# The first two mixer units of layer 2 on g times the residual sum, with two extra columns

## The edit

Norm 1 gets the treatment of norm 0. `vh` and `vl` become pairs; the second pair lies where `kstage`, `otok`, `mem_kT` and `mem_v` are. During the down projection ACT makes `vh[1]` and DVE `vl[1]`, tile by tile as the residual sums appear; before the first of them ACT waits for `y_blank`, a wait that stood ahead of the norm until now. `first_two_units` takes `vh[1]`, `vl[1]` with 322 columns: two products of k = 0 ahead of the last sums, the others behind them, the spread within k = 1. The filler matmuls are gone. After the norm DVE corrects the four tiles (`first_projections`: four linked steps for each, into `zfix`), and ACT's `z_copy` reads `zfix` for tiles 0 to 3. `rscale` is now also made at norm 1, by ACT, behind the high part of the z unit 2, which moves there, as the low part of this unit moves into DVE's norm.

Tile 4 goes to bank 6. Tiles 5, 6 and 7 go to the banks of tiles 0, 1 and 2 and wait for their copies. The slots of units 1 and 2 both come behind unit 2 (`beside`). The first memory-key transposes of layer 2 also wait for `z_cp` of tile 4. The loads of the first half of the layer-2 memory move on POOL from layer 1 to behind z unit 1.

The diff, cut to its core:

```diff
+def beside(l, i):
+    if l == 1 and i < 3:
+        return SLOTS[1] + SLOTS[2] if i == 2 else []
+    return SLOTS.get(i, [])
...
+        v_at = (mix_at + 8 * KD * T, kstage_at)
+        zfix = at("zfix", [P, 4, T], F32, mix_at + 4 * KD * T)
-        MEAN = (ps[:, BUSY, FOLD:FOLD + T], ps[:, 0, 0:T], ps[:, 3, 0:T])
+        MEAN = (ps[:, BUSY, FOLD:FOLD + T], ps[:, BUSY, FOLD:FOLD + T], ps[:, 3, 0:T])
...
+            if (l, q) == (1, 4):
+                return 6
...
+                if l == 1:
+                    pool.wait_ge(unit_done, UNIT_OF[("z", 1, 1)] + 1)
+                    load_mem_k(1, 0)
+                    load_mem_v(1, 0)
...
-                if l == 0:
-                    pool.wait_ge(tr_mm, e0 + EVENT_NO[("wink", 0, 0)] + 1)
-                    load_mem_k(1, 0)
-                    pool.wait_ge(pv_mm, j0 + 4)
-                    load_mem_v(1, 0)
...
+                if l == 1 and f < 4:
+                    act.wait_ge(zfixed, f + 1)
+                    src = zfix[:, f, :]
...
-                    hi(n + AHEAD)
+                    if l == 1 and i == 0:
+                        hi(n + 1 + AHEAD)
+                    elif l == 0 or i > 1:
+                        hi(n + AHEAD)
...
+                    if i == 3:
+                        act.wait_ge(y_blank, 16 * ROUNDS * NE // 2)
+                        v_columns(1)
+                    v_high(1, 2 * (i // 3) - 2)
+                    v_high(1, 2 * (i // 3) - 1)
-            act.wait_ge(y_blank, 16 * ROUNDS * NE // 2)
...
+            def first_projections(f):
+                t = zfix[:, f, :]
+                bank = out_bank(1, OUT_NO[("z", f)])
+                wait_out(dve, 1, ("z", f))
+                link(dve.tensor_copy(fix[:, f, :], ps[:, bank, T:TV]))
+                link(dve.scalar_tensor_tensor(t, stats[1][:, MU, :], fix[:, f, 0:1], ps[:, bank, 0:T], ALU.mult, ALU.add))
+                link(dve.tensor_tensor(t, t, rscale[1], ALU.mult))
+                dve.tensor_scalar(t, t, fix[:, f, 1:2], None, ALU.add).then_inc(zfixed, 1)
...
+                    if l == 1 and i < 2:
+                        if i == 1:
+                            lo(UNIT_OF[u] + AHEAD)
+                        for f in (2 * i, 2 * i + 1):
+                            first_projections(f)
+                        continue
...
+                if l == 1 and e == EVENTS[0]:
+                    pe.wait_ge(z_cp, 38 + 5)
...
+                if l == 1 and q == 4:
+                    pe.wait_ge(rscale_done, 2)
+                    return
-                kind, f = OUTS[q - 5 if q in MEM_LAST else q - 3]
+                kind, f = OUTS[q - 5 if q in MEM_LAST or l == 1 and q < 8 else q - 3]
...
+                pe.wait_ge(resid, KD + KD - 2)
+                pe.wait_ge(v_lo, KD + 1 + 2)
+                projection(0, 1)
+                projection(0, 2)
+                last_sums(1)
+                projection(0, 0)
+                projection(0, 3)
+                for k in range(1, KD):
+                    pe.wait_ge(v_lo, KD + 1 + k + 2)
                     for q in range(4):
+                        last = projection(k, q)
+                        if k == 1 and q == 1:
+                            spread(1)
```

More of the change, by code:

```diff
@@ L329, in build_trunk @@
         kvtok = take("kvtok", [P, 2, 3, P])
+        kstage_at = place["at"]
         kstage = take("kstage", [P, 4, 2, 256])
@@ L513, in build_trunk @@
         fixed = sem("fixed")
+        zfixed = sem("zfixed")
         xh_done = sem("xh_done")
@@ L1098, in layer_norm @@
                 act.activation(stats[L % 2][:, MU, :], MEAN[L], ACT.Copy).then_inc(mean_cp, 1)
-                if L == 0:
-                    hi(UNIT_OF[("fg", 0, 0)] + AHEAD)
-                    act.wait_ge(rstd_mm, 1)
-                    act.activation(by_fold(rscale), rstd, ACT.Copy, scale=float(D)).then_inc(rscale_done, 1)
+                if split:
+                    hi(UNIT_OF[("fg", 0, 0) if L == 0 else ("z", 1, 0)] + AHEAD)
+                    act.wait_ge(rstd_mm, L + 1)
+                    act.activation(by_fold(rscale[L]), rstd, ACT.Copy, scale=float(D)).then_inc(rscale_done, 1)
                 def rounded(f):
@@ L1137, in mixer @@
                         memory()
-                    for work in SLOTS.get(i, ()):
+                    for work in beside(l, i):
                         if work[0] == "pv" and JOBS[work[1]][0] == "smem":
@@ L1515, in layer_norm @@
                 centre_late(L, OWN_TILES[0])
-                dve.wait_ge(rscale_done if L == 0 else rstd_mm, L + 1)
+                dve.wait_ge(rscale_done if vec is not None else rstd_mm, L + 1)
                 sq = sq_dense
@@ L1542, in layer_norm @@
                         low_part(1)
-                    if f == 2 and L == 0:
-                        v_low(KD - 1)
+                    if f == 2:
+                        v_low(L, KD - 1)
                     if f >= 4:
                         low_part(f - 2)
-                    if f == 5 and L == 0:
-                        lo(UNIT_OF[("fg", 0, 0)] + AHEAD)
+                    if f == 5:
+                        lo(UNIT_OF[("fg", 0, 0) if L == 0 else ("z", 1, 0)] + AHEAD)
                     if f < 2:
@@ L1670, in _ @@
                     shift_ahead(1, 3 + 2 * part)
+                if i == 4:
+                    v_low_columns(1)
+                if p >= 1 and part == 1:
+                    v_low(1, 2 * p - 2)
+                    v_low(1, 2 * p - 1)
                 if part == 2:
@@ L2159, in first_two_units, with projection @@
                 parts = [weights(n), weights(n + 1)]
-                for k in range(KD):
-                    pe.wait_ge(xl_done, KD + k + 1)
-                    for q in range(4):
-                        wh, wl = parts[q // 2]
-                        c = slice(256 * k + 128 * (q % 2), 256 * k + 128 * (q % 2) + 128)
-                        if k == 0 and q < 3:
-                            free_bank(1, q)
-                        last = product(ps[:, out_bank(1, q), 0:T], wh[:, c], wl[:, c], xh[:, k, :], xl[:, k, :],
-                                       k == 0, k == KD - 1)
+                def projection(k, q):
+                    wh, wl = parts[q // 2]
+                    c = slice(256 * k + 128 * (q % 2), 256 * k + 128 * (q % 2) + 128)
+                    return product(ps[:, out_bank(1, q), 0:TV], wh[:, c], wl[:, c], vh[1][:, k, :], vl[1][:, k, :],
+                                   k == 0, k == KD - 1)
+                pe.wait_ge(resid, KD + KD - 2)
[7 more added lines that the diff above has]
+                    pe.wait_ge(v_lo, KD + 1 + k + 2)
+                    for q in range(4):
+                        last = projection(k, q)
+                        if k == 1 and q == 1:
+                            spread(1)
                         if k == KD - 1:
@@ L2240, in mixer @@
                         memory()
-                    for work in SLOTS.get(i, ()) if i != BETWEEN_TILES else ():
+                    for work in beside(l, i) if i != BETWEEN_TILES else ():
                         if work[0] == "pv":
```

86 lines of the change are left out of this document (47 added, 39 removed).

## What the kernel has to compute

```
for l in range(DEPTH):
    z = x @ w_in[l]   -> q, k, v, conv h/B/C, mem q, three gates
    A: sliding-window attention with sinks
    B: short gated convolution
    M: cross-attention into 256 memory tokens (softmax(qm . km) @ vm)
    m = sig(ga)*(A @ p_attn) + sig(gc)*(B @ p_conv) + sig(gm)*(M @ p_mem)
    x = LayerNorm(ALPHA*x + m @ w_o)  * ln1_g + ln1_b
    x = LayerNorm(ALPHA*x + ffn(x))   * ln2_g + ln2_b
        # ffn: dense SwiGLU in layer 1, top-2-of-8 experts in layer 2
```

## Baseline

| | us |
|---|---|
| median of 3 runs | 1553.41 (1552.87 to 1554.34) |
| the profiled execution | 1552.14 |
| its span, first to last instruction | 1550.4 |
| TensorE busy | 1520.2 |
| VectorE busy | 1123.1 |
| ScalarE busy | 927.2 |
| GpSimd busy | 146.7 |

### One profiled run, no edit

One profiled execution on the slowest core, in us unless ns is written; L12 is line 12 of the kernel. 1 busy time (PEld: TensorE's weight loads), 2 busy tenths in 40 slices (PEclk: granted clock), 3 DMA queues, 4 the chain that ended last, 5 costly groups with the idle time before them and its releaser, 6 DMA issues.

```text
span 1550.4 us, 22897 instructions
## 1 busy us (share of the span) xinstructions
PE 1520.2 (98%) x9065; PEld 1345.9 (87%) x9065; DVE 1123.1 (72%) x1044; ACT 927.2 (60%) x974; POOL 146.7 (9%) x182
## 2 busy tenths in 40 slices
PE   8999999999999999999899999999999999999996
PEld 7999999999999899999588888888888888888785
DVE  5546658844443536558698888888888888889987
ACT  5445445533333644544677777777777777777775
POOL 3203003300002103002230000000000000020000
PEclk9999999999999999999999999999999999999998
DMA  9845534695444346332799999999999999999981
GB/s 317 275 134 183 163 121 145 243 360 161 131 150 157 110 150 183 110 111 81 272 391 389 395 390 357 386 382 389 369 353 380 388 386 369 356 384 380 389 297 61
DMA packets 226425, 416.62 MB, mean 269 GB/s; under 512 B 8592, under 2 KB 110368, under 8 KB 224752
## 3 DMA queue, kind: packets, MB, share of 16 engines
q1 hardware_dynamic: 217712, 383.28, 70.2%
q0 software_dynamic: 8608, 31.89, 5.7%
HBM read 393.99 MB, written 23.11 MB: 269 GB/s over the span
## 4 chain that ended last, share of the span: by engine, by line
PE 95%; DVE 2%; ACT 1%; DMA 0%; issue 0%; POOL 0%; SPq 0%; DVEq 0%; POOLq 0%; ACTq 0%
PE ps L1908 13%; PE ps L1910 13%; PE ps L1909 13%; PE ps L2441 11%; PE ps L2443 11%; PE ps L2442 10%; PE ps L2425 5%; PE ps L2427 5%; PE ps L2426 5%; PE ps L2452 1%; PE ps L2004 1%; PE ps L1975 1%; PE ps L1943 0%; PE ps L1945 0%; PE ps L1944 0%; PE ps L2032 0%
## 5 line engine op out<-in xcount | busy, mean ns | idle before, releaser
L1310 DVE TENSOR_TENSOR low<-raw,high 128x2048 fp32r<-128x2048 f32 x264 | 603.8, 2291 | 88.2 <-ACT high L939 86.8
L939 ACT ACTIVATE high<-raw 128x2048 fp32r<-128x2048 f32 x264 | 505.9, 1919 | 199.8 <-PE ps L2443 126.8
L1320 DVE TENSOR_TENSOR low<-raw,high 128x2048 fp32r<-128x2048 f32 (+1 forms) x91 | 206.7, 2274 | 195.7 <-ACT high L932 195.6
L1908 PE MATMUL ps<-xh,high 128*128 128x320 f32 x1056 | 331.8, 314 | 4.3 <-DVE xl L1533 2.7
L1909 PE MATMUL ps<-xh,low 128*128 128x320 f32 x1056 | 327.0, 310 | 0.0
L1910 PE MATMUL ps<-xl,high 128*128 128x320 f32 x1056 | 326.9, 310 | 0.0
L2441 PE MATMUL ps<-high,xeh 128*128 128x512 f32 (+1 forms) x768 | 291.8, 380 | 2.7 <-ACT row_f L1239 2.5
L2443 PE MATMUL ps<-high,xel 128*128 128x512 f32 (+1 forms) x768 | 288.7, 376 | 0.0
L2442 PE MATMUL ps<-low,xeh 128*128 128x512 f32 (+1 forms) x768 | 287.5, 374 | 0.0
L932 ACT ACTIVATE high<-raw 128x2048 fp32r<-128x2048 f32 (+1 forms) x91 | 172.2, 1892 | 144.1 <-PE ps L1910 120.4
L1908 PEld LDWEIGHTS ps<-xh,high 128*128 128x128 f32 x1056 | 199.3, 189 | 10.9 <-issue 9.5
(11 more groups left out here) (388 smaller groups left out, 1664.8 us busy)
## 6 DMA issues: line engine op xcount, KB each, us to landing
raw<-in_exp_w_gate_dram SPq DMA_DIRECT2D x88, 1024.0 KB, 7.7
raw<-in_exp_w_up_dram SPq DMA_DIRECT2D x88, 1024.0 KB, 7.7
raw<-in_exp_w_down_dram SPq DMA_DIRECT2D x88, 1024.0 KB, 7.1
raw<-in_w_in_dram SPq DMA_DIRECT2D x37, 1024.0 KB, 5.3
ybuf<-zeros POOLq DMA_DIRECT2D x12, 1024.0 KB, 19.7
raw<-in_ffn_w_gate_dram SPq DMA_DIRECT2D x11, 1024.0 KB, 5.4
raw<-in_ffn_w_up_dram SPq DMA_DIRECT2D x11, 1024.0 KB, 6.5
raw<-in_w_o_dram SPq DMA_DIRECT2D x8, 1024.0 KB, 5.1
```

The lines of the kernel that those rows point to most:

```text
L939: act.activation(high[(N_DENSE + m) % HI_RING][:, :], raw_moe[s][:, :], ACT.Copy).then_inc(hi_done, 1)
L1310: dve.tensor_tensor(low_moe[s][:, :], raw_moe[s][:, :], high[(N_DENSE + m) % HI_RING][:, :].bitcast(F32), ALU.subtract).then_inc(lo_done, 1)
L1320: dve.tensor_tensor(low[n % RING][:, cols], raw[n % RING][:, cols], high[n % HI_RING][:, cols].bitcast(F32), ALU.subtract).then_inc(lo_don ...
L1908: pe.matmul(out, wh, ah, start=first, stop=False)
```

## Forecast, written ahead of the run

TensorE, busy for 98% of the span, was taken as the bound. New waits outweighed the norm's gain by 4.9 us: profiled 1552.14 became 1557.0, plus 1.27 to the median 1558.3; range 1555.2 to 1560.3.

## Timing with the edit

Change in run time: +0.19%.

The changed kernel takes 1556.12 us (median of 22 runs, 1554.39 to 1557.79) beside 1552.86 for the kernel before (22 runs): a ratio of 1.0019, 95% interval 1.0012 to 1.0025, so 3.3 us by the medians. Timed again beside the experiments it took 1556.65 against 1553.39, ratio 1.0016 [1.0007, 1.0025]. It is slower. Whether by more than the 0.2% that the prediction drew as its line isn't decided: 3.3 us is 0.21% of the median, the ratios are just under the line, and a part of their intervals lies beyond it. The forecast was 1558.3, 2.2 us more.

What follows compares the result with a forecast made beforehand.

Steps and rivals of the forecast that it cites:

- The gain at the norm: First two z units of layer 2: priced from norm 0, they end 5.3 us earlier, at T = 521.63.
- The chain on DVE and ACT: After T, end of the first two z units: corrections, copies and weight parts put unit 4 at T + 29.8.
- The waits: TensorE in layer 2: 1.8 us at tile 5, 5.9 at the memory-key transposes, 1.8 at the probabilities.
- The clock term: Unit 3 of layer 2: the clock drops behind the 5.9 us wait and costs 1.4 us.
- The memory loads: Layer-2 key load issued behind z unit 1: expected to land in 9 to 12 us, cost taken as 0.
- The local sum: Start of unit 4 in layer 2: 551.4 in place of 546.50, so 4.9 us later.
- The other sum, by parts: Same stretch: −5.3 and −0.4, plus waits of 1.8, 5.9, 1.8 and 1.4 of clock loss, 5.2 us.
- the last step: Whole kernel: profiled 1552.14 becomes 1557.0, and the median, 1.27 above the profile, becomes 1558.3.
- the cover of norm 0 holds here too: Rival behind norm 1: corrections and copies done before TensorE needs them, no wait, 1547.7 us; 8%.
- DVE comes free earlier: Rival behind norm 1: DVE reaches tile 0 at T, not T + 2.7; +2.2 us, 1555.6; 15%.
- The clock stays low: Rival: unit 3 wholly at half speed, or a second drop behind the third wait; +6.3 us, 1559.7; 8%.
- The key load is the last: Rival: all transfers in one line, keys landing at T + 20, cost about 3; +8 us, 1561; 3%.

Runs made afterwards that it cites:

- e6: Changed kernel with 9 plain-fp32 matmuls into an unread bank on TensorE ahead of the second wait; +5.4 us against the kernel before, ratio 1.0031.
- e1: Changed kernel with the correction of tiles 0 to 3 cut to its multiplication by 1/sigma; +0.7 us against the kernel before, ratio 1.0000.
- e3: Kernel before with only the later slots and memory loads of the change, norm 1 as before; +2.4 us against the kernel before, ratio 1.0017.
- e4: Changed kernel with tiles 4 and 5 in banks 6 and 7, copies, corrections and keys' turn reordered; −7.0 and −8.0 us against the kernel before.
- e7: Changed kernel with tile 5 in bank 7 and the keys' turn also waiting for its copy; +3.1 us against the kernel before, ratio 1.0017.
- e5: Changed kernel with 34 plain-fp32 matmuls into an unread bank on TensorE ahead of the second wait; +11.3 us against the kernel before, ratio 1.0074.

## Looking back

### Why the prediction was right, and where it was off

The mechanism was right. That the number lands inside the range is in part luck: 1556.12 lies 0.9 us above its lower end.

**The gain at the norm** was put at 5.3 from norm 0. From the last sums to the end of the two units it is 15.97 us (forecast 15.91), and with the 0.89 of the two early products the gain against the same profile is 22.12 − 15.97 − 0.89 = 5.26. Right for that profile, 6.1 and 7.1 against the two later ones.

**The chain on DVE and ACT** was right step by step. Counted from T, forecast and trace: DVE free 2.7 and 2.65; tiles 0 and 1 fixed 6.1 and 5.85; low part of unit 3 8.3 and 8.05; copy of tile 3 12.7 and 12.5; high part of unit 4 14.6 and 14.5; first exponential 18.3 and 18.1; keys' copy done 21.0 and 20.85; probabilities turned 26.8 and 26.6; unit 4 29.8 and 29.6. The sizes came from norm 0 and from the same steps in the kernel before, and the step that no row showed, a tensor-scalar on 320 columns, took 0.39 where I had put 0.4. The rule of the Trainium skill on perf modes, cited there, agrees in the direction: the two-source step beside it took 0.49. That the rate is double these two durations do not show.

**The waits** were forecast as 1.8, 5.9 and 1.8 and came as 1.6, 5.45 and 0.35, with 2.8 of clock loss for 1.4. The drop itself is what the rule of the Trainium skill cited there (TensorE: Matmul & The Clock Gate, Why this matters for your kernels) warns of; the trace agrees, with a granted clock of 0.50 behind the wait of 5.45. The clock term was mis-sized by half, the third wait by as much the other way, and they cancel, since unit 3 lies beside the chain. The prediction said so ("3.2 without the clock's loss, with the same end"), and e6 showed it. It did not follow the thought to its end: a longer third wait brings a drop of its own, which e1 and e6 put at 1.5 us.

**The memory loads** cost nothing in the changed kernel, as forecast; the estimate of 9 to 12 us for the landing held (9.8, and 11.0 in e3).

**The local sum** was +4.9. From the first profile of before to that of after, counted from the first sums of norm 1 to the keys' second turn, it is 49.42 less 44.61, 4.81. The other sum, by parts, was 5.2, and the same parts as measured (5.3 and 0.4 gained; 1.6, 5.45 and 0.35 of waits and 2.8 of clock) make 4.5, so it too is off by the edges, 0.3, now the other way.

**What failed is the last step**, "the median shown is 1.27 above it, so 1558.3": the local sum was carried over to the median as if the norm in that profile were the usual one. Its 2.7 us wait is 3.4 in the two later profiles, so the change takes away more than the profile shows; against them the stretch gives +4.0 and +3.0, and the medians say +3.3. The 1.27 has a second fault: the 1553.41 behind it is the median of three runs, and over 22 runs the median is 1552.86. Of the 2.2 us between 1558.3 and 1556.12 this is 0.55, and the local sum, 4.9 for 3.3, the other 1.6. The 0.77 for slower by over 0.2% hung on these terms as well: with ratios of 1.0019 and 1.0016 the kernel may well belong to the 0.15 that was given to a smaller difference. The range, 1555.2 to 1560.3, holds the result because its lower end was left for an earlier DVE. (That rival was itself priced at 1555.6, not 1555.2.) That the luck of the first profile is the whole of the 1.6 us between 4.9 and 3.3 is inferred from three profiles, not measured in the timed runs, and for e4 and e3 the medians differ from the stretches by another one to two microseconds, for which I have no cause.

**The rivals.** That the cover of norm 0 holds here too is refuted by the three waits; e4 shows that it could be made to hold. "DVE comes free earlier" is refuted by 2.65. Its time, 1555.6, lies nearer to the measured 1556.12 than the forecast does, so the time alone would have spoken for the wrong mechanism; only the trace tells the two apart. "The clock stays low" was half right on the clock (it stayed low for the first 4.1 of unit 3's 9.1 us) and wrong on its price. "The key load is the last" did not happen in the changed kernel and did in e3, where nothing else held up the turn.

### What to carry to other kernels

Work put between a product and its copy is not paid where it is done but where the first consumer of a buffer behind it waits: list who frees what on each engine's queue, and order the copies by when they are due, not by tile number. That order (with one more tile in a bank of its own, which in e7 changed nothing by itself), not the idea, made the difference between +3.3 and −8.0 us here. Before adding a local gain or loss to a median, profile the base more than once and see whether the very stretch that changes repeats itself. And a wait in the middle of a chain, or a low clock beside it, has no price of its own; take the end of the chain away first. The time of a kernel can fit two mechanisms at once: name beforehand the row that tells them apart.

### What was not expected of the hardware

- A norm whose DVE and GpSimd steps read SBUF at the same time has two forms, 0.7 us apart (0.55 and 4.17, or 1.26 and 3.81), and falls into one or the other from execution to execution (the short form in one of four profiles).
- Waits of 2.94 and 2.96 us, after 7 us of steady matmuls at full clock, were followed by the half clock (e1, e6) for long enough to cost 1.5 us, and so was one of 2.78 in e3 (1.6 us). Waits of 2.48 (e1), 1.58 and 1.03 were not.
- A 128x320 matmul of plain fp32 operands took 0.54 us at full clock (34 in 18.4, from the start of the filler to the keys' turn in e5), against 0.147 for one in the fast format.
